# A 2048-wide hybrid network on one core: joints without a meeting, a shared softplus, and seven steps of each RW pair moved

## The chip, the core and the metric

The kernel runs on one core of a Trainium2 chip. The time is the device time of one execution in microseconds (us), for all layers of the network from the inputs in HBM to the output in HBM. Lower is better.

## What is computed

256 tokens of width 2048, with 16 learned ones in front in the first block (so 272 positions there), go through two blocks. The first has an even layer (convolution mixer "ab") and an odd layer, whose mixer is shown, each followed by a gated feed-forward part of width 5632. The second has one layer with three mixers side by side (an SSD, an HGRN and an RGLRU recurrence), again with a feed-forward part, and a last norm. All is float32.

```python
def mixer_cd(h, w_in, gla_w2, gla_b, ...):
    z = h @ w_in
    z_gla, z_rw = z[..., :GLA_COLS], z[..., GLA_COLS:]
    q, k, v, go, glr = jnp.split(z_gla.astype(jnp.float32), _splits(GLA_SIZES), axis=-1)
    log_a = jax.nn.log_sigmoid(glr @ gla_w2.astype(jnp.float32) + gla_b) / GLA_GATE_NORM
...
def rwkv7_scan(r, w, k, v, kk, a):
    """RWKV-7 state recurrence. All (B,L,H,N). State S (B,H,N_v,N_k):
    S_t = S_{t-1} (diag(w_t) - kk_t^T (a_t*kk_t)) + v_t^T k_t ; y_t = S_t r_t."""
...
for i in range(DEPTH):
    hn = rmsnorm(h, norm_mix[i])
...
    h = h + mix.astype(h.dtype)
    h = h + conv_ffn(rmsnorm(h, norm_ffn[i]), ffn_w_up[i], ffn_dw[i], ffn_w_down[i]).astype(h.dtype)
```

## The kernel before

**Weight products.** Every dense product is made of tiles of 128 outputs by 272 (later 256 or 258) positions. Weights come in parts of 8 k tiles (128 x 1024 numbers, one DMA of 512 KB on SP's queue into `raw`). ACT rounds a part to `w_hi` (L321), DVE subtracts to get the rest `w_lo` (L327), and PE makes three matmuls of each k tile: `w_hi` by the high part of the activations, `w_hi` by the low part, `w_lo` by the high part (L359 to L361 inside loops, L443 to L445 in the phases spoken of here). A ring of four parts lies between the engines. A norm is a column factor `norm_mix` and, per token, the reciprocal root of the mean of squares; the squares are summed on PE (L553), the root is made by ACT (L571).

**Phases.** "ab", the feed-forward part twice (`up..`, `down..`, loops on the device), "mid", the feed-forward part twice, "two", its feed-forward part, the end. At the joint of the first feed-forward part and "mid" all engines meet (`meet`, "ffn0"); then `norm_scalar` and `norm_vector` make the normalised `xm_hi`, `xm_lo` (L588, L584), and PE starts on "mid" when the first of them is there.

**"mid"** is a phase of jobs (an output tile each: glr, q, k, v and go for GLA, then the RW tiles, then the output products "o" and "y" over the concatenated results). GLA is four heads of chunked gated attention. RW is 16 heads of 64, treated in eight pairs. Each pair has an edge (16 first positions; `edge_vector`, `edge_scalar`, `edge_tensor`) and a body of two tiles of 128 positions (tt = 1, 2; `body_*`), and two pairs overlap in lanes 0 and 1. A body tile goes through the steps x (chunk products), masks m and y, powers p2, p4, p8 of a triangular matrix, y4, y8, z1, w, gh and fe on PE, with a step of the same name and an underscore for the DVE or ACT operations that follow it: z1_ copies (L1321), t16 is ACT's copy (L1444), t32 is DVE's subtraction (L1324), gh_ is ACT's copy (L1447), fe_ is a block of DVE copies and additions (L1331 to L1342). After tile 2 follow s6, s7, s8 (the states of later chunks, one addition each, L1279), `out`, `y`, `sums`, `centred`, `squared`, `squares`, `log` and the gated `end`. `keys` (L1200, L1202), `gates` (PE, L1483), `rates`, `norm`, `cum`, `decays` (ACT, L1393 to L1398), `bonus` and `ready` (DVE, L1226 to L1234) belong to the edge.

**What sets the order.** Each engine runs its own program in order. In "mid" every such step has a position, counted in weight parts: `rw_start(p)` + the number in `EDGE_AT` or `BODY_AT`, where `rw_start(p)` is 58.1 + 6p, and 0.125 is one k tile. PE's steps are put between k tiles. On DVE and ACT the steps of all threads (two edges, two bodies, GLA, the concatenation `cd_*`) are sorted by position, and a step at position x comes behind the rounding or splitting and the tile work of all parts below the whole number in x. The RW tile work comes at every second part: ACT copies the result with the factor `ommu` (L1772), DVE adds the shifted tap (L1793). Waits are on counters of finished steps (BODY_V, BODY_S, BODY_T and so on).

**The concatenation** for "o": ACT copies the two GLA groups at `CD_AT` = o + 0.2, DVE subtracts at +0.01 (L1730). **"two"** starts with dt: softplus by `log1p_vector` (L1833 to L1848) on 16 x 256 numbers, one with heads as rows; later the same function on 128 x 8 numbers for RGLRU's lambda. Between them DVE makes convolutions (L2163) and low parts (L2175) on which PE waits.

Of the kernel before, what the change touches and what calls it, by code (L numbers as in the profile page):

```python
# [2851 lines left out]
```

## Time and profile before

| what | before |
| --- | --- |
| median of 3 runs (lowest, highest) | 3615.66 us (3605.95, 3620.56) |
| profiled execution | 3620.43 us |
| its span | 3618.7 us |
| DVE busy | 2314.1 us (64%) |
| ACT busy | 1849.2 us (51%) |
| "mid" | about 1171 to 1945 us |
| its eight RW pairs | 1430 to 1890 us, a pair every 55.35 us |
| start of "two" | about 2724 us |

The span is that of the profiled execution; what lies around it is 1.7 us. Busy times are sums over operations, so two engines may be busy at once, and the busy time of an engine tells nothing of its place in the chain of waits.

### The profile page before, as it was taken

The page shows a single profiled execution, that of the slowest core. Times are in us where ns is not written, and L with a number is a line of the kernel's source. Part 1 is how long each engine was busy: PE and PEld are TensorE (multiplying, and loading weights), DVE is VectorE, ACT ScalarE, POOL GpSimd, SP SyncE. Part 2 cuts the span into 40 slices and gives each one's busy share as a digit, 9 for nine tenths or more (in the row PEclk, how much of TensorE's full clock was granted, in tenths as well). Part 3 has the DMA queues.
Part 4 walks back from the last instruction along what each step waited for, and adds up shares of the span by engine and source line. Part 5 has one row for each costly group of instructions (what it writes and reads, how often), then busy time and mean ns, then how long its engine had stood idle before and what let it go on. Part 6 is the DMA issues. An engine that isn't in the chain of part 4 may idle for free.

```text
span 3618.7 us, 76714 instructions
## 1 busy us (share of the span) xinstructions
PE 3510.9 (97%) x29352; PEld 3434.0 (95%) x29352; DVE 2314.1 (64%) x3501; ACT 1849.2 (51%) x2670; POOL 323.5 (9%) x363
## 2 busy tenths in 40 slices
PE   8999999999999998999899999999997999999998
PEld 7999999999999998888889999999997999999998
DVE  5786666556665535666656666677668658666555
ACT  4775555444444534444435555444565465574443
POOL 2881100000001000000004000000131000000000
PEclk9999999999999999999999999999999999999999
DMA  5665566666656543212125666766564665566664
GB/s 160 177 178 165 163 176 172 177 185 176 181 167 175 157 125 99 65 54 59 53 82 170 179 176 182 201 179 184 171 189 133 172 165 147 152 164 187 187 186 140
DMA packets 1103744, 561.77 MB, mean 155 GB/s; under 512 B 23044, under 2 KB 1101462, under 8 KB 1103526
## 3 DMA queue, kind: packets, MB, share of 16 engines
q1 hardware_dynamic: 1102309, 554.58, 54.5%
q8 instruction: 143, 2.34, 0.3%
q0 software_dynamic: 624, 2.13, 0.2%
q10 hardware_dynamic: 608, 2.23, 0.2%
q14 instruction: 60, 0.48, 0.0%
HBM read 556.77 MB, written 2.10 MB: 154 GB/s over the span
## 4 chain that ended last, share of the span: by engine, by line
issue 64%; PE 25%; DVE 4%; POOLq 3%; ACT 2%; DVEq 2%; SPq 1%; POOL 0%; DMA 0%; ACTq 0%
PE ps L359 5%; PE ps L361 5%; PE ps L360 5%; PE ps L443 3%; PE ps L444 3%; PE ps L445 3%; POOLq L489 2%; DVEq L679 1%; POOLq L940 1%; DVE w_lo L327 1%; ACT w_hi L321 1%; DVE arena L682 1%; SPq L2527 0%; ACT arena L643 0%; ACT L647 0%
## 5 line engine op out<-in xcount | busy, mean ns | idle before, releaser
L327 DVE TENSOR_TENSOR w_lo<-raw,w_hi 128x1024 fp32r<-128x1024 f32 (+1 forms) x1136 | 1341.6, 1197 | 732.0 <-ACT w_hi L321 723.6
L321 ACT ACTIVATE w_hi<-raw 128x1024 fp32r<-128x1024 f32 (+1 forms) x1136 | 1133.4, 1014 | 482.5 <-PE ps L445 267.5
L359 PE MATMUL ps<-x_hi,w_hi 128*128 128x272 f32 (+1 forms) x2816 | 804.1, 286 | 1.6 <-DVE w_lo L327 1.6
L360 PE MATMUL ps<-x_lo,w_hi 128*128 128x272 f32 (+1 forms) x2816 | 802.8, 285 | 0.0
L361 PE MATMUL ps<-x_hi,w_lo 128*128 128x272 f32 (+1 forms) x2816 | 802.8, 285 | 0.0
L443 PE MATMUL ps<-x_hi,w_hi 128*128 128x256 f32 (+2 forms) x2512 | 716.4, 285 | 28.1 <-DVE w_lo L327 10.6
L444 PE MATMUL ps<-x_lo,w_hi 128*128 128x256 f32 (+2 forms) x2512 | 710.2, 283 | 0.0
L445 PE MATMUL ps<-x_hi,w_lo 128*128 128x256 f32 (+2 forms) x2512 | 710.1, 283 | 0.0
L359 PEld LDWEIGHTS ps<-x_hi,w_hi 128*128 128x128 f32 x2816 | 533.8, 190 | 3.6 <-DVE w_lo L327 3.2
L361 PEld LDWEIGHTS ps<-x_hi,w_lo 128*128 128x128 f32 x2816 | 533.8, 190 | 0.0
L360 PEld LDWEIGHTS ps<-x_lo,w_hi 128*128 128x128 f32 x2816 | 533.8, 190 | 0.0
L443 PEld LDWEIGHTS ps<-x_hi,w_hi 128*128 128x128 f32 (+1 forms) x2512 | 477.0, 190 | 32.0 <-issue 18.2
L445 PEld LDWEIGHTS ps<-x_hi,w_lo 128*128 128x128 f32 (+1 forms) x2512 | 476.0, 189 | 0.3
L444 PEld LDWEIGHTS ps<-x_lo,w_hi 128*128 128x128 f32 (+1 forms) x2512 | 474.7, 189 | 0.5
L359 PE MATMUL ps<-hid_hi,w_hi 128*128 128x272 f32 (+1 forms) x1408 | 397.1, 282 | 1.5 <-DVE w_lo L327 1.5
L360 PE MATMUL ps<-hid_lo,w_hi 128*128 128x272 f32 (+1 forms) x1408 | 396.4, 282 | 0.0
L361 PE MATMUL ps<-hid_hi,w_lo 128*128 128x272 f32 (+1 forms) x1408 | 396.4, 282 | 0.0
L443 PE MATMUL ps<-xm_hi,w_hi 128*128 128x272 f32 (+2 forms) x944 | 290.8, 308 | 11.3 <-DVE xm_lo L584 5.3
L643 ACT ACTIVATE arena<-arena,vec 128x272 f32<-128x272 f32 (+1 forms) x176 | 91.1, 518 | 379.2 <-DVE arena L678 379.2
L682 DVE SCALAR_TENSOR_TENSOR arena<-arena,vec 128x271 f32<-128x271 f32 (+1 forms) x352 | 173.6, 493 | 171.8 <-ACT arena L643 141.8
L445 PE MATMUL ps<-xm_hi,w_lo 128*128 128x272 f32 (+2 forms) x944 | 275.8, 292 | 0.0
L444 PE MATMUL ps<-xm_lo,w_hi 128*128 128x272 f32 (+2 forms) x944 | 275.3, 292 | 0.0
(553 smaller groups left out, 5383.5 us busy)
## 6 DMA issues: line engine op xcount, KB each, us to landing
raw<-ffn_w_up SPq DMA_DIRECT2D x352, 512.0 KB, 4.5
raw<-w_in SPq DMA_DIRECT2D x232, 512.0 KB, 3.8
raw<-cd_w_in SPq DMA_DIRECT2D x100, 512.0 KB, 3.8
raw<-ffn_w_down SPq DMA_DIRECT2D x128, 384.0 KB, 3.5
raw<-ab_w_in SPq DMA_DIRECT2D x80, 512.0 KB, 3.8
raw<-ffn_w_down SPq DMA_DIRECT2D x128, 320.0 KB, 3.3
raw<-w_out SPq DMA_DIRECT2D x48, 512.0 KB, 4.2
raw<-ab_w_out SPq DMA_DIRECT2D x32, 512.0 KB, 4.0
```

The lines of the kernel that those rows point to most:

```text
L321: nc.scalar.activation(w_hi[:, j % SLOTS, 0:kt], raw[:, j % RING, 0:kt], ACT.Copy).then_inc(rounded, 1)
L327: nc.vector.tensor_tensor(w_lo[:, j % SLOTS, 0:kt], raw[:, j % RING, 0:kt], w_hi[:, j % SLOTS, 0:kt].bitcast(F32), ALU.subtract).then_inc( ...
L359: nc.tensor.matmul(acc, w_hi[:, j % SLOTS, k, 0:w], mh, start=first, stop=False)
L360: nc.tensor.matmul(acc, w_hi[:, j % SLOTS, k, 0:w], ml, start=False, stop=False)
L361: last = nc.tensor.matmul(acc, w_lo[:, j % SLOTS, k, 0:w], mh, start=False, stop=end)
L443: nc.tensor.matmul(acc, w_hi[:, j % SLOTS, k, 0:w], mh, start=(k0 + k == 0), stop=False)
L444: nc.tensor.matmul(acc, w_hi[:, j % SLOTS, k, 0:w], ml, start=False, stop=False)
L445: last = nc.tensor.matmul(acc, w_lo[:, j % SLOTS, k, 0:w], mh, start=False, stop=(k0 + k == kt - 1))
L489: pool.drain()
L643: nc.scalar.activation((f_gate if is_gate else f_val)[:, s, 0:w], f_raw[:, u % 2, 0:w], ACT.Copy, scale=ffn_tap(layer, f, 2, is_gate, i, s ...
L679: dve.drain()
L682: mm = nc.vector.scalar_tensor_tensor(out=dst[:, s, back:w], in0=raw_[:, 0:w - back], scalar=ffn_tap(layer, f, 2 - back, is_gate, i, s), i ...
```

## The change

1. **Feed-forward to "mid".** The meeting is gone. In the last feed-forward loop ACT writes `xm_hi` = h x `norm_mix` and DVE `xm_lo` tile by tile, without the root. PE starts glr at once, sums the squares after two parts. ACT makes the root in SBUF (`m_root`), and DVE multiplies every result of "mid" by it. DVE also takes over from ACT the copies of q, k, v, glr and the factor `ommu` of the RW tiles, so an RW tile is three operations on DVE and none on ACT.
2. **GLA's end.** The eight multiplications by the gate go from positions 56 and 57 to 59.1 and 60.4, half of those before them one part later; `keys` goes from -0.53 to -0.27.
3. **Concatenation.** ACT copies the GLA groups 1.15 parts earlier, DVE subtracts them separately.
4. **"two".** dt is turned to tokens as rows; one `log1p_vector` on 128 x 40 numbers serves dt (32 columns) and lambda (8), and the result is turned back for the running sum.
5. **RW steps.** Of tile 1 z1, w, gh, fe and x, of tile 2 w, gh and fe, and s7 and s8 go back by one to three k tiles.

```diff
@@ last feed-forward loop: ACT, then DVE
+                    nc.scalar.activation(tile_of(xm_hi, u // 2, i, 2), tile_of(h, u // 2, i, 2), ACT.Copy,
+                                         scale=col("norm_mix", i * 2 + (DK + u // 2))).then_inc(norm_hi[2], 1)
...
+            dve.wait_ge(norm_hi[2], i * 2 + (s + 1))
+            nc.vector.scalar_tensor_tensor(out=tile_of(xm_lo, s, i, 2), in0=tile_of(h, s, i, 2), scalar=col("norm_mix", i * 2 + (DK + s)),
+                                           in1=tile_of(xm_hi, s, i, 2).bitcast(F32), op0=ALU.mult, op1=ALU.subtract).then_inc(norm_lo[2], 1)
@@ GLA's end
         for u in range(2):
+            if u:
+                yield GLA_END + 4
             nc.vector.tensor_tensor(o_gla[:, u::2], o_gla[:, u::2], g_x, ALU.mult)
...
-                yield GLA_END + 4 + k // 4
+                yield GLA_END + (7.1, 8.4)[k // 4]
@@ tables of RW
-    EDGE_AT = dict(keys=-0.53, gates=0.02, rates=0.72, norm=0.72, ln=0.72, cum=0.72, decays=2, bonus=0.87, bonusP=2, ready=2,
+    EDGE_AT = dict(keys=-0.27, gates=0.02, rates=0.72, norm=0.72, ln=0.72, cum=0.72, decays=2, bonus=0.87, bonusP=2, ready=2,
...
-                  y41=7.2, y81=7.71, diag=7.2, y8_1=7.71, z11=7.71, z1_1=7.71, t161=7.71, w1=7.71, t321=7.71, gh1=7.93,
-                  gh_1=7.93, fe1=7.93, fe_1=7.93, x2=8.84, m2=8.84, y2=8.84, tok2=9.49, p22=9.7, p2_2=9.7, p42=9.91, p4_2=10.64,
-                  q42=9.91, p82=10.64, p8_2=10.83, y42=10.64, y82=10.83, y8_2=10.83, z12=11.22, z1_2=11.22, t162=11.22, w2=11.22,
-                  t322=11.22, gh2=11.46, gh_2=11.46, fe2=11.46, fe_2=11.46, s6=12.63, s6_=12.63, s7=12.63, s7_=12.63, s8=12.78,
-                  s8_=12.78, out=13.16, y=13.16, sums=13.76, centred=13.76, squared=14.01, squares=14.01, log=14.01, gate=17.21,
+                  y41=7.2, y81=7.71, diag=7.2, y8_1=7.71, z11=7.84, z1_1=7.84, t161=7.84, w1=7.97, t321=7.97, gh1=8.2,
+                  gh_1=8.2, fe1=8.33, fe_1=8.33, x2=8.97, m2=8.97, y2=8.97, tok2=9.49, p22=9.7, p2_2=9.7, p42=9.91, p4_2=10.64,
+                  q42=9.91, p82=10.64, p8_2=10.83, y42=10.64, y82=10.83, y8_2=10.83, z12=11.22, z1_2=11.22, t162=11.22, w2=11.35,
+                  t322=11.35, gh2=11.59, gh_2=11.59, fe2=11.72, fe_2=11.72, s6=12.63, s6_=12.63, s7=12.76, s7_=12.76, s8=12.9,
+                  s8_=12.9, out=13.16, y=13.16, sums=13.76, centred=13.76, squared=14.01, squares=14.01, log=14.01, gate=17.21,
@@ concatenation
-    CD_AT = MID_PARTS["o"] + 0.2
+    CD_AT, CD_LOW = MID_PARTS["o"] - 0.95, (MID_PARTS["o"] - 0.94, MID_PARTS["o"] - 0.03)
@@ "mid" on ACT
-                nc.scalar.activation(z, acc, ACT.Copy, scale=ommu[:, tile:tile + 1]).then_inc(z_tap, 1)
@@ "mid" on DVE
-                dve.wait_ge(z_tap, t + 1)
+                p, m = (t - 2) // 3, (t - 2) % 3
+                result_ready(dve, ph["mid"], 0, u)
+                nc.vector.tensor_tensor(acc[:, 0:T], acc[:, 0:T], m_root[:], ALU.mult)
...
+                dve.drain()
+                nc.vector.tensor_scalar(z, acc[:, 0:T], ommu[:, tile:tile + 1], None, ALU.mult)
+                dve.drain()
@@ "two" on DVE
-        log1p_vector(dve, c_e, c_s, c_s2, c_log, step)
...
+        log1p_vector(dve, sp_e, sp_s, sp_s2, sp_log, step)
...
-        dve.wait_ge(lru_s, LRU_S["lambda"])
-        log1p_vector(dve, l_lam[:, 0], l_lam[:, 1], l_lam[:, 2], l_lam[:, 3])
@@ the programs of the engines
-            meet(act, "ffn0")
-            norm_scalar(act, 2, 0, True, "down01", hi=xm_hi)
             mid_scalar(act)
...
-            meet(dve, "ffn0")
-            norm_vector(dve, 2, 0, lambda k: col("norm_mix", DK + k), hi=xm_hi, lo=xm_lo)
             mid_vector(dve)
```

Lines of the changed kernel are shifted: 321 is 322, 327 is 328, 1279 is 1290, 1321 is 1332, 1331 is 1342, 1447 is 1458, 1453 and 1455 are 1464 and 1466, 1483 is 1494, and the RW tile is L1810, L1818, L1820.

**The first place** is ACT in an RW pair, at tile 1 of the body in lane 1, from the tile's copy (L1772, before) or the rounding of a part to the copy gh_. Before:

```order
L1772 ACTIVATE arena<-ps,ommu 128x272 [waits rw_body0_tensor,multiplied]
L1447 ACTIVATE arena<-ps 128x256 [waits rw_body1_tensor]
L1393 ACTIVATE arena<-arena 128x272 [waits rw_edge0_vector]
L1394 ACTIVATE arena<-arena 128x272
L1395 ACTIVATE arena<-arena 128x272
L1396 ACTIVATE arena<-arena 128x8
L1398 ACTIVATE arena<-arena 128x272
L1450 ACTIVATE arena<-arena 128x258 [waits rw_body0_vector]
L1453 ACT_TABLE_LOAD
L1453 ACTIVATE arena<-ps,eps 128x258 [waits rw_body0_tensor]
L1455 ACT_TABLE_LOAD
L1455 ACTIVATE arena<-arena 128x258
```

Now:

```order
L322 ACTIVATE w_hi<-raw 128x1024 [waits multiplied,loaded2]
L1404 ACTIVATE arena<-arena 128x272 [waits rw_edge0_vector]
L1405 ACTIVATE arena<-arena 128x272
L1406 ACTIVATE arena<-arena 128x272
L1407 ACTIVATE arena<-arena 128x8
L1409 ACTIVATE arena<-arena 128x272
L1461 ACTIVATE arena<-arena 128x258 [waits rw_body0_vector]
L1464 ACT_TABLE_LOAD
L1464 ACTIVATE arena<-ps,eps 128x258 [waits rw_body0_tensor]
L1466 ACT_TABLE_LOAD
L1466 ACTIVATE arena<-arena 128x258
L1458 ACTIVATE arena<-ps 128x256 [waits rw_body1_tensor]
```

The copy gh_ (L1447, now L1458) stood ahead of the decays and the log part; it now stands behind both, and the tile's copy is gone.

**The second place** is DVE at tile 1 of the body in lane 0, from the copy z1_ on. Before (the `ready` block, L1226 to L1234, follows behind the fe block):

```order
L1321 COPY arena<-ps 128x256 [waits rw_body0_tensor]
L1324 TENSOR_TENSOR arena<-arena,ps 128x256 [waits rw_body0_tensor]
L1357 SCALAR_TENSOR_TENSOR arena<-ps,arena 128x258 [waits rw_body1_tensor]
L327 TENSOR_TENSOR w_lo<-raw,w_hi 128x1024 [waits rounded]
L1793 SCALAR_TENSOR_TENSOR arena<-ps,vec,arena 128x271 [waits z_tap]
L1331 COPY arena<-ps 128x192 [waits rw_body0_tensor]
L1333 COPY arena<-ps 128x64
L1337 TENSOR_TENSOR arena<-arena,ps 64x3x64
L1340 TENSOR_TENSOR arena<-arena,ps 64x64
L1337 TENSOR_TENSOR arena<-arena,ps 64x3x64
L1340 TENSOR_TENSOR arena<-arena,ps 64x64
L1341 COPY arena<-ps 128x128
```

Now:

```order
L1332 COPY arena<-ps 128x256 [waits rw_body0_tensor]
L328 TENSOR_TENSOR w_lo<-raw,w_hi 128x1024 [waits rounded]
L1810 TENSOR_TENSOR ps<-ps,m_root 128x272 [waits multiplied]
L1818 TENSOR_SCALAR arena<-ps,ommu 128x272 [waits rw_body1_tensor]
L1820 SCALAR_TENSOR_TENSOR arena<-ps,vec,arena 128x271
L1335 TENSOR_TENSOR arena<-arena,ps 128x256 [waits rw_body0_tensor]
L1237 TENSOR_TENSOR arena<-arena 128x272 [waits rw_edge1_scalar]
L1238 TENSOR_TENSOR arena<-arena 128x272
L1239 TENSOR_TENSOR arena<-arena 128x272
L1241 TENSOR_TENSOR arena<-arena 128x272
L1242 TENSOR_TENSOR arena<-arena 128x272
L1243 TENSOR_TENSOR arena<-arena 128x272
```

The fe block (L1331, now L1342) follows one row behind the last row shown, the `ready` block's seventh; t32 (L1324, now L1335) has come behind the split and the three operations of the RW tile.

**The third place** is DVE from s6 to s8 of tile 2 in lane 1 (L1279, now L1290). Before:

```order
L1279 TENSOR_TENSOR arena<-arena,ps 128x64 [waits rw_body1_tensor] x2
L1205 TENSOR_SCALAR arena<-ps 128x240 [waits rw_edge1_scalar]
L1206 TENSOR_SCALAR arena<-ps 128x32
L1209 SCALAR_TENSOR_TENSOR arena<-seg,arena 128x272 [waits seg_made]
L1210 TENSOR_SCALAR arena<-arena,vec,omka 128x272
L1212 TENSOR_TENSOR arena<-arena 128x272
L1213 TENSOR_TENSOR arena<-arena 128x16
L1215 TENSOR_TENSOR arena<-arena 128x256
L1216 TENSOR_TENSOR arena<-arena 128x272
L1279 TENSOR_TENSOR arena<-arena,ps 128x64 [waits rw_body1_tensor]
L1295 COPY arena<-ps 128x256 [waits rw_body0_tensor]
L1296 TENSOR_TENSOR arena<-arena,ps 128x256
```

Now (from the fifth row of the norm and cum block, L1216 to L1227, on; s6 stands ahead of that block, alone):

```order
L1223 TENSOR_TENSOR arena<-arena 128x272
L1224 TENSOR_TENSOR arena<-arena 128x16
L1226 TENSOR_TENSOR arena<-arena 128x256
L1227 TENSOR_TENSOR arena<-arena 128x272
L1290 TENSOR_TENSOR arena<-arena,ps 128x64 [waits rw_body1_tensor]
L1306 COPY arena<-ps 128x256 [waits rw_body0_tensor]
L1307 TENSOR_TENSOR arena<-arena,ps 128x256
L1230 TENSOR_TENSOR arena<-arena 128x272 [waits rw_edge1_scalar]
L1232 SCALAR_TENSOR_TENSOR arena<-arena,vec 128x272
L1233 TENSOR_TENSOR arena<-arena 128x272
L328 TENSOR_TENSOR w_lo<-raw,w_hi 128x1024 [waits rounded]
L1290 TENSOR_TENSOR arena<-arena,ps 128x64 [waits rw_body1_tensor]
```

Before, s7 stood with s6 (the row with x2) and s8 behind the cum block. Now s7 stands behind that block, and s8 behind q4 (L1306, L1307), three more operations and a split.

On PE, between the fe products of tile 2 (L1654 to L1657) and the gates (L1483) stood the products x1 of the next pair and four k tiles; now x1 stands ahead of gh2, and two k tiles are left there.

## Rows read from the trace of the kernel before

**Rows 1.** Page, busy time of the engines, share of the span, instructions

```profile
PE 3510.9 (97%) x29352; PEld 3434.0 (95%) x29352; DVE 2314.1 (64%) x3501; ACT 1849.2 (51%) x2670; POOL 323.5 (9%) x363
```

**Rows 2.** Waits of PE: who releases it, us in total, times, longest

```profile
PE ps L1462 <- DVE arena L1321: 9.0, 16, 0.6
PE ps L1644 <- ACT arena L1447: 7.6, 16, 0.5
PE ps L443 <- DVE x_lo L2175: 7.1, 1, 7.1
...
PE ps L1483 <- DVE arena L1202: 6.5, 1, 6.5
PE ps L443 <- DVE xm_lo L584: 5.3, 1, 5.3
PE ps L443 <- DVE xm_lo L1730: 5.2, 1, 5.2
...
PE ps L553 <- POOLq L492: 4.0, 2, 2.0
```

**Rows 3.** Stretches: length; busy and count on PE, PEld, DVE, ACT, POOL; PEclk, DMA, GB/s

```profile
1168.00:1176.00 8.00, 0.82 (x3) 0.30 (x2) 5.06 (x11) 4.21 (x6) 3.02 (x5) 0.76 0.61 171
1176.00:1184.00 8.00, 7.38 (x38) 4.50 (x39) 7.91 (x13) 4.51 (x5) 0.00 (x0) 0.60 0.32 92
...
1402.00:1412.00 10.00, 10.00 (x57) 9.11 (x57) 6.09 (x15) 6.93 (x10) 0.00 (x0) 0.72 0.21 55
1505.00:1560.00 55.00, 51.64 (x518) 47.00 (x516) 35.50 (x91) 24.06 (x52) 0.00 (x0) 1.00 0.22 59
...
2724.00:2766.00 42.00, 26.35 (x197) 25.19 (x195) 35.62 (x86) 19.43 (x33) 3.63 (x4) 0.88 0.41 113
```

**Rows 4.** Timeline of PE: start, duration, operation; products, gates, out

```profile
1392.25 0.29 PE L443 MATMUL ps<-xm_hi,w_hi 128*128 128x272 f32 x1
...
1392.62 0.29 PE L443 MATMUL ps<-xm_hi,w_hi 128*128 128x272 f32 x1
...
1543.30 0.57 PE L1483 MATMUL ps<-arena,pair_ones 128*128 128x240 f32 x2
...
1552.22 1.00 PE L1677 MATMUL ps<-arena 64*64 64x32 f32 x14
```

**Rows 5.** DVE by form, 2727 to 2767.3 us: busy us, mean ns of one, idle before

```profile
L1844 DVE TENSOR_TENSOR arena<-arena 16x256 f32<-16x256 f32 x8 | 3.3, 410 | 0.3
L1846 DVE TENSOR_SCALAR arena<-arena 16x256 f32<-16x256 f32 x8 | 2.3, 282 | 0.6
...
L1835 DVE RECIPROCAL arena<-arena 16x256 f32<-16x256 f32 x1 | 1.7, 1742 | 0.1
```

**Rows 6.** Timeline of DVE in "two": first and last of the 128x8 chain

```profile
2761.47 0.16 DVE L1833 TENSOR_SCALAR lam_at<-lam_at 128x8 f32<-128x8 f32 x1
...
2767.14 0.17 DVE L2208 TENSOR_SCALAR lam_at<-lam_at 128x8 f32<-128x8 f32 x1
```

**Rows 7.** Timeline of ACT: table load and exponential of the log part

```profile
1567.35 1.28 ACT L1455 ACT_TABLE_LOAD   x1
1568.64 0.42 ACT L1455 ACTIVATE arena<-arena 128x258 f32<-128x258 f32 x1
```

**Rows 8.** Timeline of DVE: first and last of the ready block

```profile
1512.44 0.44 DVE L1226 TENSOR_TENSOR arena<-arena 128x272 f32<-128x272 f32 x1
...
1514.72 0.43 DVE L1234 TENSOR_TENSOR work<-ps,arena 128x272 f32<-128x272 f32 x1
```

**Rows 9.** Timeline of DVE: fe block, keys, split, s8

```profile
1540.01 0.36 DVE L1331 COPY arena<-ps 128x192 f32<-128x192 f32 x1 [2.68 <-PE ps L1657]
...
1542.18 0.44 DVE L1202 TENSOR_TENSOR arena<-arena 128x272 f32<-128x272 f32 x1
...
1545.40 1.23 DVE L327 TENSOR_TENSOR w_lo<-raw,w_hi 128x1024 fp32r<-128x1024 f32 x1
...
1551.39 0.21 DVE L1279 TENSOR_TENSOR arena<-arena,ps 128x64 f32<-128x64 f32 x1
```

More of the change, by code:

```diff
@@ L200, in build @@
     spare, _ = place("spare", [P, 2048], F32, x_off + 8 * DK * SEQ)
+    m_root, _ = place("m_root", [P, T], F32, x_off + 8 * DK * T + 4 * (1024 + T))
     lam_at, _ = place("lam_at", [P, 40])
@@ L294, in settle @@
         eng.sem_inc(passed, 1)
-    MEETINGS = order("ffn0", "out")
+    MEETINGS = order("out")
     def load_phase(sp, p, between=None):
@@ L708, in add @@
         def add(i, u):
-            if u == 2 and layer and f:
-                low_input(i, 0)
+            if u == 2 and f:
+                (low_input if layer else low_mid)(i, 0)
             if u % 2:
@@ L1716, in cd_scalar @@
             if g == 0:
-                result_ready(act, ph["mid"], 0, MID["o"] - 1)
+                act.wait_ge(multiplied, ph["mid"].base + ph["mid"].first[MID["o"] - 1] + 1 + SLOTS)
                 act.wait_ge(gla_v, GLA_V["end"])
@@ L1991, in work @@
                 result_out(act, "two", 0, u)
-                nc.scalar.activation(c_e, c_dt, ACT.Abs, bias=small[:, 0:1])
-                nc.scalar.activation(l_lam[:, 0], cols("rglru_lambda_2", CW), ACT.Abs)
-                act.drain()
-                nc.scalar.activation(c_e, c_e, ACT.Exp, scale=-1.0).then_inc(ssd_s, 1)
-                nc.scalar.activation(l_lam[:, 0], l_lam[:, 0], ACT.Exp, scale=-1.0).then_inc(lru_s, 1)
+                nc.scalar.activation(c_pre, c_dt, ACT.Identity, bias=small[:, 0:1]).then_inc(ssd_s, 1)
+                nc.scalar.activation(sp_e[:, ROWS_SP:], cols("rglru_lambda_2", CW), ACT.Abs)
+                nc.scalar.activation(sp_x[:, ROWS_SP:], cols("rglru_lambda_2", CW), ACT.Copy, scale=-1.0)
                 return
@@ L2017, in two_scalar @@
         done = lambda ins: ins.then_inc(ssd_s, 1)
+        upto(3)
+        act.wait_ge(ssd_t, SSD_T["dt_turned"])
+        nc.scalar.activation(sp_e[:, 0:ROWS_SP], ps[:, 5, 0:ROWS_SP], ACT.Abs)
+        nc.scalar.activation(sp_x[:, 0:ROWS_SP], ps[:, 5, 0:ROWS_SP], ACT.Copy)
+        act.drain()
+        done(nc.scalar.activation(sp_e, sp_e, ACT.Exp, scale=-1.0))
         upto(16)
@@ L2384, in two_tensor @@
         two_roots_tensor(pe)
+        upto(3.5)
+        pe.wait_ge(ssd_s, SSD_S["dt_x"])
+        for j in range(TOKT):
+            mm = nc.tensor.transpose(ps[:, 5, j * SH:(j + 1) * SH], c_pre[:, j * P:(j + 1) * P], ident[0:SH, 0:SH])
+        done(mm)
+        upto(12)
+        pe.wait_ge(ssd_v, SSD_V["dt_tok"])
+        for j in range(TOKT):
+            mm = nc.tensor.transpose(ps[0:SH, 6, j * P:(j + 1) * P], c_tok[:, 1, j], ident[:])
+        done(mm)
         upto(17)
         pe.wait_ge(ssd_s, SSD_S["to_end"])
-        for n, src in enumerate((c_cum, c_dt, c_dec)):
+        for n, src in enumerate((c_cum, c_dec)):
             for j in range(TOKT):
@@ L2835, in _ @@
             sum_squares(pool, "down01", 0)
-            for name in MEETINGS:
-                meet(pool, name)
-                if name in behind:
-                    behind[name]()
+            phases_out(pool, "mid")
+            mid_pool(pool)
+            level_pool(pool)
+            sum_two(pool)
+            two_pool(pool)
+            meet(pool, "out")
 def kernel(**inputs):
```

101 lines of the change are left out of this document (53 added, 48 removed).

## The prediction

> **What bounds the kernel now.** I read the busy times first: TensorE (PE) works 3510.9 us of the 3618.7 [rows 1], so this is a kernel of weight products with small holes, and a change can win only what the holes hold (some 95 us in all), or open new ones. Next the waits of PE by releaser [rows 2], which show where the holes lie. Five lie at joints of stages: 5.3 us on `xm_lo` L584 and 2.0 us on the meeting (POOLq L492) where the feed-forward block ends and "mid" begins, 6.5 us on L1202 at the end of GLA, 5.2 us on `xm_lo` L1730 before the concatenated product, 7.1 us on `x_lo` L2175 near the start of "two". The others repeat in each RW pair and are small: up to 0.6 us at L1462 (16 times) and 0.5 at L1644 (16). Then the stretches [rows 3]: the joints cost twice, since the granted clock is 0.60 and 0.72 in the stretches behind two of them, while one pair's stretch, 55 us, has PE busy 51.64 us at clock 1.00, VectorE (DVE) 35.50 and ScalarE (ACT) 24.06. So inside a pair DVE and ACT have room on average; what counts there is the order in which they serve PE.
>
> **The joints: what is gained.** The stretch 1168 to 1184 has PE busy 0.82 + 7.38 us: 7.8 idle. Its 38 matmuls of the second half take 7.38 us; a k tile of three matmuls takes 0.37 us at full clock (1392.25 to 1392.62, [rows 4]), so 38 would take 4.7: 2.7 more. The change lets PE start on unnormalised `xm_hi` and `xm_lo`, so both go, less about 0.5 us for the last tile's low part: **-10 us**. The tile work that makes them (16 ACT copies, 16 DVE operations of some 0.5 us) lies in the last feed-forward loop, beside PE; if that cover were gone it would cost up to 8. GLA's end: 6.5 us idle and, from 57 matmuls in 10.0 us at clock 0.72 against 7.1, 2.9: 9.4. Moving eight multiplications behind keys and gates takes away the wait for `keys`, but the same work then stands before x0 and m0 and new copies by DVE stand ahead of it; I take half, **-5** (1 to 10). Before the concatenated product: 5.2 idle, and for the clock behind it 2.4, less than at GLA's end as the gap is shorter: 7.6 together, less 1.3 for a DVE subtraction of `g1` that now stands in a running RW chain and 0.5 for the other: **-5.8** (3 to 7.6). In "two" DVE is busy nearly without break from 2727 to 2767 and PE idles 15.7 of 42 us [rows 3]. The chain on 16x256 is 8 x (0.41 + 0.28) + 1.74 + seven single operations of about 0.36, 9.8 us, 11.7 with the gaps between them, the one on 128x8 runs from 2761.47 to 2767.31, 5.8 us [rows 5, 6]; both become one chain of the small kind on 128x40, 24 steps of 0.25 us, 6.3 with its end. Of the 11.2 us saved I put 9.7 on the path, and 2.5 of lowered clock: **-12** (8 to 14). Sum of the joints **-33** (22 to 43).
>
> **The RW pairs: what is lost.** SP's queue keeps its order, on POOL one load waits for other semaphores, and no moved step issues a DMA. z11 (65.81 to 65.94) passes nothing: 0. Moving a step by one to three k tiles gives its waits 0.37 us of weight products each; that is as long as the gaps it aims at. But a step's position also ranks it in the queues of DVE and ACT, whose own large steps (rounding, splitting, the tile of an even part) stand at whole positions, and several moves cross one.
> (a) *w1, gh1, fe1 of tile 1.* For the first pair `rw_start` is 58.1: t321 moves from 65.81 to 66.07, so past 66; gh_1 and fe_1 go from 66.03 to 66.3 and 66.43, so past `decays` and `ready` of the next pair (66.1) and `log` of the last one (66.11). On ACT the copy for gh stood ahead of the five exponentials and the log part; now behind (the second place of the order). The log part is a table load 1.28, Ln, another load 1.28, Exp 0.42 [rows 7], Ln being of Exp's size. PE now comes with the squares, two k tiles (0.75), then gh, so it has 0.75 + 0.25 + 0.37 us for what ACT needs about 3 us for. On DVE t32 and the fe block stand behind the split (1.23), three tile operations (like L1226, L1200 and a tap: 0.43 + 0.36 + 0.5) and the `ready` block, seven operations from 1512.44 to 1515.15, 2.7 us [rows 8], and x2's masks behind one more split. Walking PE's order against these I get gaps of 1.8 us at squares, 1.75 at fe and 0.2 at x2, against about 1.4 us of gaps before: 2.4 per pair. With its edges: 1.2 + 6 x 2.4 + 0.8 = **+16**.
> (b) *gh2, fe2 behind the next pair's x1.* At 11.59 + 58.1 = 69.69 gh2 passes x1 of the next pair, 5.5 + 64.1 = 69.6; t322 passes the last pair's end block (69.35), four operations of DVE. Before, DVE took the fe block as fe2 ended and keys behind it, 1540.01 to 1542.62 [rows 9], and PE had x1 and four k tiles as cover and reached the gates at 1543.30 [rows 4], 0.7 us later. Now x1 comes ahead of gh2, and between fe2 and the gates stand two k tiles, 0.75 us, against 2.62: a gap of 1.9, and 0.85 at x1, whose `ready` isn't in time, less the 0.5 that gh2's wait gives back: 2.3 per pair, 1.5 + 6 x 2.3 + 0.3 = **+15.5**.
> (c) *s7, s8.* These are one 0.22 us addition each on DVE, and `out` on PE waits for the last. Before, s8 is done at 1551.6, 9 us behind keys [rows 9]. Now s7 stands behind the norm and cum block (2.65 us), s8 at position 12.9 + 58.1 = 71.0 behind q4 and the bonus (0.8 + 1.3) and a split (1.15); with the masks (2.8), a split, the three tile operations (1.45 with their drains) DVE is busy for 12.0 us from keys on, while PE reaches `out` 8.9 us after the gates (1543.30 to 1552.22, [rows 4]): **+3.1** per pair, 6 x 3.1 + 2 = **+20.5**.
> Sum **+52**. The bounds: 35, if half of (a) and (b) is hidden by waits that are there already, and 62, if the copies that ACT loses and DVE gains (0.8 us more of DVE for each of three tiles per pair) are on the path as well.
>
> A term that no row prices is the clock behind new gaps of about 2 us. From below it is 0: the gaps of 0.5 us leave the clock at 1.00 over whole pairs [rows 3]. From above, each pair loses what the joint at GLA's end lost, 2.9 us, 8 times: 23. The gaps of 5 to 7 us all lowered it, and these are nearer to the small ones in length but come in threes; I take a third, **+8**.
>
> In all -33 + 52 + 8 = **+27 us**: 3620.43 of the profiled execution becomes 3647.5. That execution lies 4.8 above the median of the runs, 3615.66, so the median becomes **3643**.
>
> One rule speaks to (a). In the trace the load takes 1.28 us and the following ACTIVATE starts 0.01 us after it (1567.35 to 1568.64, [rows 7]). The Trainium skill, "ScalarE: Activation LUTs", section "What ACT_TABLE_LOAD costs", adds a drain of some 1.38 us to each switch, 2.66 in all; by it the two loads ahead of the gh copy would cost 2.8 us more per pair, an estimate of about +19 us over seven pairs on top of (a). The trace speaks against it: no such drain shows there, so the sum leaves it out.
>
> **Rivals.** *Hidden crossings, faster.* The moves do what their size says: every gap at the moved steps (four per pair of 0.5 to 0.6, [rows 2]) shrinks by a k tile, 8 x 4 x 0.37 = 12 us, and what crosses in the queues finds room in DVE's 19.5 and ACT's 31 idle us of a pair. Then 3615.7 - 33 - 12, about 3570. It decides by exposure: below about 2 us of gaps opened per pair the kernel is faster by over 0.5% (18 us; about what a measurement of this kernel can tell from no change). For it speaks the low share of DVE; against it that `out` alone needs 3.1 us more by a chain without a break.
> *Half of it, no change.* If PE's gaps overlap (a wait at squares lets the fe block run ahead, a late `out` gives the log part its time), the 52 become about 30 and the clock stays: 3616.
> *The clock falls in every pair*: 23 instead of 8 and the upper 62: 3668. The joints' stretches speak for it, the length of the gaps against.
> *The change doesn't do what it says at the joints* (PE waits for `xm_lo` or the new chain anyway): I count it into the ends of the -33.
>
> **Numbers.** The forecast has 0.47 (its own range 3628 to 3657), half of it 0.23, the clock 0.17, hidden crossings 0.13. Faster by over 0.5% (under 3597.6): the last, 0.13. Within 0.5% (to 3633.7): 0.23 and the low end of the forecast's, 0.26. Slower 0.61. The range leaves out the hidden crossings and 0.05 above: 3602 to 3672.
>
> **What would show it.** The order of the waits: new large entries for the squares and fe products released by ACT's gh copy and DVE, for the gates product (L1483 before) released by keys, and for `out` released by the s8 addition, 2 to 3 us each, seven or eight times; a pair of some 63 us instead of 55; the entries for L584, L1730, L1202 and the meeting gone or under 1.5 us. If the pairs stay under 57 us I am wrong about the queues, and if "two" still has 15 us of idle PE, about the chain.

## The result and the profile after

The changed kernel takes **3669.3 us** (median; 3665.9 to 3670.0), the kernel before beside it 3613.6 us. The ratio is **1.0145**, with a 95% interval of 1.0127 to 1.0163, so 46 to 59 us slower, where 27 were forecast. The time lies in the range, near its upper end, and on the forecast side, with twice the loss.

The page of the changed kernel, busy times (columns as in [rows 1]):

```profile
PE 3544.2 (97%) x29354; PEld 3459.3 (94%) x29354; DVE 2333.7 (64%) x3550; ACT 1834.7 (50%) x2641; POOL 325.0 (9%) x363
```

PE does the same work and is busy 33 us longer than in [rows 1]. Its waits (who releases it, us in total, times, longest) tell where it newly stands idle, to be read against [rows 2]:

```profile
PE ps L1688 <- DVE arena L1290: 15.6, 8, 2.2
PE ps L1494 <- DVE arena L1213: 12.7, 7, 1.9
PE ps L1697 <- ACT arena L1461: 9.9, 7, 1.6
...
PE ps L1655 <- ACT arena L1458: 7.7, 6, 1.3
...
PE ps L2422 <- DVE arena L2225: 4.2, 1, 4.2
PE ps L554 <- POOLq L493: 4.0, 2, 2.0
...
PE ps L1473 <- DVE arena L1332: 3.0, 16, 0.2
...
PE ps L1512 <- DVE arena L1245: 2.6, 1, 2.6
```

Gone from the list are L584, L1730, L2175 and the 6.5 us for `keys` of [rows 2]; the wait of two norms' sums for POOL (L554, L553 before) is as it was. In place of the joints stand `out` (L1688) waiting for s8, 15.6 us, the gates (L1494) waiting for `keys`, 12.7, the squares (L1697), 9.9, and fe (L1655), 7.7 in six gaps. The first gates' gap is split up: 1.6 at L1494, 2.6 at x0 (L1512) for `ready`. In "two" the turning of dt (L2422) waits once, 4.2 us, for the new chain.

For the balance I cut the execution at four events on PE: the second norm's sums, the second pair's gates, the eighth pair's gates, the third norm's sums. The stretches between them, before and after (length; PE busy and count; PEld, DVE, ACT, POOL; PEclk; DMA; GB/s):

```profile
1170.60:1435.90 265.30, 250.23 (x1895) 235.70 (x1896) 128.06 (x183) 117.09 (x163) 2.74 (x7) 0.95 0.48 131
1435.90:1766.30 330.40, 309.23 (x3067) 281.79 (x3066) 209.19 (x536) 142.79 (x301) 0.00 (x0) 0.99 0.22 59
1766.30:1947.10 180.80, 165.69 (x1515) 157.02 (x1513) 114.01 (x233) 82.94 (x147) 23.26 (x17) 0.98 0.35 101
```

```profile
1173.60:1421.60 248.00, 239.15 (x1849) 228.28 (x1848) 130.62 (x198) 103.90 (x134) 2.07 (x6) 0.98 0.51 138
1421.60:1815.10 393.50, 344.54 (x3066) 308.02 (x3064) 225.56 (x570) 134.63 (x281) 0.00 (x0) 0.91 0.18 49
1815.10:2006.80 191.70, 174.06 (x1513) 163.94 (x1513) 115.79 (x239) 81.71 (x145) 23.26 (x17) 0.95 0.33 95
2787.40:2829.40 42.00, 34.30 (x273) 33.13 (x273) 36.50 (x79) 24.61 (x39) 2.10 (x2) 0.96 0.59 164
```

The fourth row of after is the stretch of "two" that answers to 2724 to 2766 in [rows 3] (DVE's second convolution result comes at 2787.9 for 2724.5). The first stretch, with the joint and GLA's end, is 17.3 us shorter, and the norm's sums before it begin 3.0 later, behind two parts of glr that now come first. The pairs take 393.5 us in place of 330.4, **+63**. The last stretch, which holds the tail of the pairs and the concatenated product, takes 10.9 more. The rest, from 1947.1 to the last norm at 3603.2 and from 2006.8 to 3648.6, is 14.3 shorter. Together +45.3, as the two spans (3618.7 and 3664.1) say.

The 63 us have two parts, both readable in the rows: PE is busy 344.54 us in place of 309.23 for the same 3066 matmuls, which is the clock (0.91 for 0.99), **35**; and it stands idle 49.0 in place of 21.2, **28**. One pair, of 67.9 us, shows where (timeline of PE, the rows with idle time before them):

```profile
1615.12 0.83 PE L1494 MATMUL ps<-arena,pair_ones 128*128 128x240 f32 x2 [1.84 <-DVE arena L1213]
...
1624.73 0.44 PE L1574 MATMUL ps<-arena 128*128 128x64 f32 x2 [0.37 <-DVE arena L1290]
...
1628.17 3.15 PE L1688 MATMUL ps<-arena 64*64 64x32 f32 x32 [2.18 <-DVE arena L1290]
...
1641.73 0.70 PE L1697 MATMUL ps<-arena,pair_ones 128*128 128x258 f32 x2 [1.57 <-ACT arena L1461]
...
1645.57 0.43 PE L1655 MATMUL ps<-arena 128*64 128x128 f32 x2 [1.32 <-ACT arena L1458]
```

```profile
1629.00:1636.00 7.00, 6.94 (x43) 6.74 (x42) 1.94 (x3) 0.55 (x2) 0.00 (x0) 0.51 0.29 77
1636.00:1673.00 37.00, 32.82 (x323) 28.99 (x323) 22.63 (x60) 13.83 (x31) 0.00 (x0) 1.00 0.22 58
1673.00:1677.00 4.00, 4.00 (x21) 3.59 (x21) 0.00 (x0) 0.00 (x0) 0.00 (x0) 0.57 0.00 0
```

The gates have 1.84 us, out 2.18, the squares 1.57, fe 1.32. Behind the gap at out PE is busy throughout, and for seven microseconds the granted clock is at the lower of its two levels (PEclk 0.51, 1.2 GHz for 2.4), with two shorter such stretches, behind the gates and at 1673, at half speed too. In [rows 3] the clock of a whole pair was 1.00.

### The profile page after: what moved, and what is told of

Same layout as the page of the kernel before. It is cut to its first block, busy times and chain, and to the rows that moved or that the text cites. A ratio compares the mean times of both kernels' runs of the same rounds, so it can differ in the third digit from the quotient of the medians.

```text
span 3664.1 us, 76799 instructions
## 1 busy us (share of the span) xinstructions
PE 3544.2 (97%) x29354; PEld 3459.3 (94%) x29354; DVE 2333.7 (64%) x3550; ACT 1834.7 (50%) x2641; POOL 325.0 (9%) x363
## 4 chain that ended last, share of the span: by engine, by line
issue 82%; PE 10%; POOLq 4%; DVE 1%; SPq 1%; POOL 1%; ACT 0%; DVEq 0%; DMA 0%; ACTq 0%
PE ps L444 3%; PE ps L446 3%; PE ps L445 3%; POOLq L490 2%; POOLq L949 1%; POOLq L514 1%; SPq L2566 0%; DVE w_lo L328 0%; POOL side L517 0%; DVE arena L2198 0%; PE ps L2447 0%; SPq L310 0%; POOLq L2706 0%; DVE arena L589 0%; PE ps L2465 0%
## 5 line engine op out<-in xcount | busy, mean ns | idle before, releaser
L444 PEld LDWEIGHTS ps<-x_hi,w_hi 128*128 128x128 f32 (+1 forms) x2512 | 475.8, 189 | 16.9 <-issue 10.9
L444 PE MATMUL ps<-xm_hi,w_hi 128*128 128x272 f32 (+2 forms) x944 | 301.2, 319 | 0.0
## 6 DMA issues: line engine op xcount, KB each, us to landing
raw<-ffn_w_down SPq DMA_DIRECT2D x128, 384.0 KB, 3.5
```

Of the source, the lines that this page charges most:

```text
L444: nc.tensor.matmul(acc, w_hi[:, j % SLOTS, k, 0:w], mh, start=(k0 + k == 0), stop=False)
```

## The experiments

Every run was made beside the kernel before on the same chip; its median there was 3620.6 to 3623.2 us, so medians are compared within a few us. Single executions of one kernel spread over up to 42 us. Where it matters I therefore read the stretch of the pairs in the profiled execution too (from the second to the eighth gates), which leaves out what scatters elsewhere; it is one execution of each.

### The table alone, and its three groups

**e1** is the changed kernel with all of `BODY_AT` as before (keys and every joint stay changed). **e2**, **e3** and **e4** each put one group of the moves back in:

```diff
 # e2: tile 1
-z11=7.71, z1_1=7.71, t161=7.71, w1=7.71, t321=7.71, gh1=7.93, gh_1=7.93, fe1=7.93, fe_1=7.93, x2=8.84, m2=8.84, y2=8.84
+z11=7.84, z1_1=7.84, t161=7.84, w1=7.97, t321=7.97, gh1=8.2, gh_1=8.2, fe1=8.33, fe_1=8.33, x2=8.97, m2=8.97, y2=8.97
 # e3: tile 2
-w2=11.22, t322=11.22, gh2=11.46, gh_2=11.46, fe2=11.46, fe_2=11.46
+w2=11.35, t322=11.35, gh2=11.59, gh_2=11.59, fe2=11.72, fe_2=11.72
 # e4: s7 and s8
-s7=12.63, s7_=12.63, s8=12.78, s8_=12.78
+s7=12.76, s7_=12.76, s8=12.9, s8_=12.9
```

> The changed kernel with the old numbers of all RW steps (BODY_AT as before; keys and the joints stay changed). Theory: the whole loss comes from the moved steps' rank in the queues of DVE and ACT (gaps of 1.3 to 2.2 us, and the clock that falls behind them), and by the landmarks the joints gained 14 us up to the second gates and 15 in two: 3580 to 3590, gates every 55 to 57 us, clock 1.00 in the pairs. Rival: the extra work of DVE (three operations per RW tile in place of one) opens the gaps: then 3640 or more, pairs above 62 us, and the gaps at gates and out stay near 2 us.

> As e1, and of the moves only those of tile 1 (z1, w, gh, fe, x2 and their DVE and ACT steps). Theory: gaps at squares 1.6 us and at fe 1.3 us in each pair and nothing at gates and out, clock 1.00 behind them: e1 + 10 to 18 us. Rival (the clock falls behind any gap over 1 us): e1 + 30 us or more.

> As e1, and of the moves only those of tile 2 (w, gh, fe). Theory: a gap of 1.9 us at the gates and x1 ahead of gh2, half clock for 3 to 7 us in each pair: e1 + 25 to 45 us. Rival (gap without the clock): e1 + 12 to 16 us.

> As e1, and of the moves only s7 and s8, half a microsecond of DVE work per pair. Theory: out waits 2 to 3 us for s8 in each pair and half clock for nearly 7 us follows: e1 + 30 to 45 us. Rival (out waits because the gates were late already, so the move alone costs little): e1 + under 10 us.

| run | median us | ratio to before (interval) | pairs' stretch | over e1, median |
| --- | --- | --- | --- | --- |
| e1, old table | 3588.5 | 0.9918 (0.9892 to 0.9945) | 333.8 | |
| e2, tile 1 | 3608.1 | 0.9974 (0.9949 to 0.9998) | 352.3 | +19.6 |
| e3, tile 2 | 3615.1 | 0.9979 (0.9963 to 0.9994) | 351.6 | +26.6 |
| e4, s7 and s8 | 3624.6 | 1.0018 (0.9997 to 1.0038) | 356.7 | +36.1 |
| all (the change) | 3669.3 | 1.0145 (1.0127 to 1.0163) | 393.5 | +80.8 |

The joints alone make the kernel 33 us faster (20 to 39 by the interval), and the moved steps cost 81, of which the three groups make up 82 one by one. That these sums meet so closely is in part chance, since each median is uncertain by several us. The stretches of the pairs say the same: 18.5, 17.8 and 22.9 us over e1, together 59, for 60 in the change. The rival of e1, DVE's extra work, is out: with three operations per RW tile in place of one, a pair takes 55.9 us for 55.35. The stretches of the pairs (columns as above), e1, e2, e3 and e4:

```profile
1421.50:1755.30 333.80, 309.61 (x3066) 281.72 (x3066) 226.36 (x572) 135.22 (x282) 0.00 (x0) 0.99 0.21 58
1755.30:1928.70 173.40, 163.16 (x1514) 154.89 (x1512) 115.82 (x237) 82.02 (x145) 23.26 (x17) 1.00 0.36 105
```

```profile
1434.20:1786.50 352.30, 319.93 (x3066) 288.83 (x3066) 226.02 (x573) 134.64 (x281) 0.00 (x0) 0.97 0.20 55
```

```profile
1426.00:1777.60 351.60, 320.46 (x3065) 289.43 (x3065) 226.13 (x571) 135.31 (x281) 0.00 (x0) 0.97 0.20 55
```

```profile
1420.80:1777.50 356.70, 323.70 (x3067) 293.78 (x3066) 227.06 (x573) 135.30 (x281) 0.00 (x0) 0.96 0.20 54
```

Against e1's 309.6 us busy and 24.2 idle, tile 1 adds 8 us of idle time and 10 of clock, tile 2 adds 7 and 11, s7 and s8 9 and 14. The three amounts of clock add up to 35 us, which is what all groups together lose in the change, and those of idle time to 24 for 25. The large gaps of each group are those that its own order gives (waits of PE from 1440 to 1880, e2, e3, e4):

```profile
PE ps L1655 <- ACT arena L1458: 11.8, 14, 1.3
PE ps L1697 <- ACT arena L1461: 9.9, 7, 1.6
```

```profile
PE ps L1494 <- DVE arena L1213: 11.1, 6, 1.9
```

```profile
PE ps L1688 <- DVE arena L1290: 15.2, 7, 2.2
```

In e2 seven of the fourteen waits at L1655 are the large ones of tile 1; the others are tile 2's and were there before. In e4 five of the seven gaps at out lie in the stretch of the pairs.

Moving two additions of 0.2 us per pair costs 36 us. The texts of e3 and e4 held; in e2 the gaps are as expected and the median lies 2 us above, but the clock was to stay at 1.00, and it does so only in two of the six pairs, of 57.8 us; three others take 59 to 61 at 0.92 to 0.97.

### Later, but with the order kept

**e6** takes e3's positions and moves the neighbours along:

```diff
-x1=5.5, ... gate=17.21, end=17.25
+x1=5.75, ... gate=17.36, end=17.4
```

> As e3 (the tile 2 moves alone, to the same positions), but with x1 of the next pair at 5.75 in place of 5.5 and gate and end at 17.36 and 17.4, so that x1 again follows gh2 and fe2 on PE, and t32 again stands ahead of the last pair's end block on DVE. Theory: the rank is what costs, so nearly all of e3's loss goes: e1 + 0 to 6 us, the gates' gap under 0.5 us. Rival (three k tiles later is too late in itself, since the gates then have two k tiles of cover in place of four): e1 + 15 us or more.

Measured: 3593.1 us, ratio 0.9922 (0.9892 to 0.9952), so e1 + 4.5 where e3 was e1 + 26.6. The stretch of the pairs is e1's again, though gh2 and fe2 are one and two k tiles later than in e1:

```profile
1428.50:1761.60 333.10, 310.63 (x3066) 281.48 (x3065) 227.09 (x573) 135.64 (x283) 0.00 (x0) 0.99 0.22 58
```

For tile 2 it is the rank that costs, not the later position. For tile 1's group and for s7 and s8 no such run was made.

### Later, short of any crossing

**e7** is e1 with z11, z1_1, t161 at 7.84 and w1, t321 at 7.88 (65.98). **e8** adds, for PE alone, w2 11.35, fe2 11.59 and x1 5.65. **e10** adds s7, s7_ at 12.7.

> As e1, with z1 of tile 1 one k tile later (7.84) and w and t32 of tile 1 two (7.88, position 65.98, short of 66), so nothing changes its rank on DVE or ACT. Theory: the wait of w for the copy of z1 (0.56 us) shrinks by a k tile, 0.37 us: gates every 55.5 us in place of 55.9, e1 - 3 us. Rival: the gap moves to the next step and nothing is won: e1, 55.9 us.

> As e7, and of tile 2 only PE's steps one k tile later (w 11.35, fe 11.59) and x1 at 5.65, so that PE keeps its order; the DVE and ACT steps keep their old numbers. Theory: two more of the small gaps (z1 to w, gh to fe) shrink by 0.37 us each, and the gates, 0.7 us behind keys before, lose one k tile of cover without a gap: 54.8 to 55.2 us per pair, e1 - 6 to - 9 us. Rival: gates wait again: 55.9 us or more.

> As e8, and s7 one k tile later (12.70, position 70.80, still short of the cum block at 70.82, so its rank stays). Theory: the gap between s6 and s7 shrinks too, 54.7 to 55.0 us per pair, 3 us less than e8. Rival: the norm block waits with it and the next step is late: as e8.

| run | median us | ratio (interval) | pairs' stretch |
| --- | --- | --- | --- |
| e7 | 3586.6 | 0.9917 (0.9887 to 0.9948) | 332.3 |
| e8 | 3586.9 | 0.9910 (0.9878 to 0.9942) | 330.0 |
| e10 | 3584.8 | 0.9912 (0.9894 to 0.9931) | 328.9 |

The stretches fall in the expected direction, by 1.5, 2.3 and 1.1 us, less than the 3 us that e7 and e10 each hoped for, and the medians cannot tell the four apart; e8's median was to lie 6 to 9 us under e1 and lies 1.6 under it. In e8 the gates, with three k tiles of cover in place of four, don't wait; a pair of e8 takes 55.2 to 55.6 us where the clock holds. So the idea of the moves, more cover for the short waits, is sound and worth about 5 us in all, by one profiled execution of each; what spoilt it were the crossings. e1, e7, e8 and e10 all beat both kernels, by 0.8 to 0.9% against before.

### Useless products in the gaps

The larger part of the loss is the clock, so the next question was whether idle PE lowers it. **e5** puts products that nobody reads ahead of out's wait in the changed kernel; **e9** also ahead of the gates' and fe's waits; **e11** and **e12** do it in e4 and e3, where a pair has a single large gap. The loops around the last two are left out here (in e9 both are in a helper).

```diff
 # e5 and e11 (18 of them in e11)
             yield at("out")
+            if p < 5:
+                other = 1 - bank("mid", ph["mid"].parts[int(at("out"))][0])
+                for _ in range(16):
+                    nc.tensor.matmul(ps[:, other, T:512], xm_hi[:, 0, 0:P], xm_hi[:, 1, 0:512 - T], start=True, stop=True)
             vector("s8")
 # e9 (14 of them, 1 < p < 7) and e12 (15 of them, 1 < p)
+                nc.tensor.matmul(ps[:, X, 0:240], xm_hi[:, 0, 0:P], xm_hi[:, 1, 0:240], start=True, stop=True)
             vector("keys")
 # e9, 9 of them, tile 1, p < 6
+                nc.tensor.matmul(ps[:, B, 0:240], xm_hi[:, 0, 0:P], xm_hi[:, 1, 0:240], start=True, stop=True)
                 scalar(f"gh{tt}")
```

> The changed kernel, with 16 useless products of 240 columns (fp32r, about 0.11 us each, into columns that nobody reads) on PE ahead of out's wait for s8, in the first five pairs. Nothing is due earlier by them, so out starts when it did. Theory: the granted clock falls behind the gap because PE stood idle; with the gap filled the seven microseconds at 0.50 behind out become 1.00, 3.4 us per pair, 5 pairs: 17 us less than the changed kernel (about 3652). Rival (the clock falls from the small products of out, or from something outside PE): no change, 3669, and the stretch at 0.50 stays.

> As e5, and useless products also ahead of the gates' wait for keys (14, pairs 2 to 6) and ahead of fe's wait for the gh copy at tile 1 (9, pairs 0 to 5). No gap over 1.6 us is left in the pairs (that at squares stays). Sums over the stretch from the second to the eighth gates: the changed kernel loses 35 us there to the clock and e5 22. Theory: idle PE is what lowers the clock, so under 10 us are lost and the gates come every 62 to 64 us in the filled pairs. Rival (filling gaps does not keep the clock, e5's difference was chance): 25 us or more.

> As e4 (only s7 and s8 moved: one large gap per pair, at out), with 18 useless products ahead of out's wait in pairs 0 to 4. e4 lost 15 us to the clock between the second and the eighth gates. Theory (the idle of this gap lowers the clock): under 5 us lost there, pairs of 57.7 us in place of 59.7, e4 - 10 us. Rival (the clock behind out falls with a longer pair or with out's own small products, filled or not): 12 to 15 us lost, pairs of 59.7 us.

> As e3 (only tile 2's steps moved: one large gap per pair, at the gates), with 15 useless products ahead of the gates' wait from pair 2 on. e3 lost 12 us to the clock in that stretch. Theory: under 4 us lost, pairs of 57.2 us in place of 59, e3 - 8 us. Rival: 10 us or more lost, pairs of 59 us.

| run | median us | against | pairs' stretch |
| --- | --- | --- | --- |
| e5 | 3665.6 (3645.6 to 3678.8) | the change, 3669.3 | 380.9 (393.5) |
| e9 | 3656.5 (3646.6 to 3669.9) | the change, 3669.3 | 384.0 (393.5) |
| e11 | 3613.5 (3599.6 to 3617.8) | e4, 3624.6 | 346.1 (356.7) |
| e12 | 3607.1 (3592.0 to 3614.9) | e3, 3615.1 | 347.4 (351.6) |

In e11 the place is easy to see. A pair of e4 and one of e11, each 13 us from the gates to out, the five behind out, and the rest:

```profile
1595.00:1608.00 13.00, 10.56 (x89) 9.48 (x87) 11.32 (x27) 7.41 (x13) 0.00 (x0) 1.00 0.15 42
1608.00:1613.00 5.00, 4.94 (x37) 4.79 (x36) 1.25 (x3) 0.55 (x2) 0.00 (x0) 0.66 0.38 104
1613.00:1655.00 42.00, 38.88 (x402) 35.03 (x401) 26.17 (x70) 15.29 (x33) 0.00 (x0) 1.00 0.19 51
```

```profile
1590.00:1603.00 13.00, 12.57 (x106) 11.51 (x105) 11.40 (x27) 7.42 (x13) 0.00 (x0) 1.00 0.15 40
1603.00:1608.00 5.00, 4.83 (x48) 4.49 (x46) 2.01 (x4) 0.55 (x2) 0.00 (x0) 1.00 0.41 108
1608.00:1648.00 40.00, 36.99 (x387) 33.33 (x387) 24.92 (x68) 15.29 (x33) 0.00 (x0) 1.00 0.20 54
```

And out's row on PE, in e4 and in e11 with the useless products ahead of it:

```profile
1607.03 2.29 PE L1688 MATMUL ps<-arena 64*64 64x32 f32 x32 [2.19 <-DVE arena L1290]
```

```profile
1599.75 2.17 PE L1683 MATMUL ps<-xm_hi 128*128 128x240 f32 x18
1602.11 2.29 PE L1692 MATMUL ps<-arena 64*64 64x32 f32 x32 [0.18 <-DVE arena L1290]
```

out starts 11.4 us behind the gates either way (1595.6 and 1590.7); only PE is not idle before it. Behind it the clock is 1.00 where it was 0.66, with 48 matmuls in five us for 37. Over the pairs' stretch, e11 and e12:

```profile
1420.30:1766.40 346.10, 323.18 (x3156) 293.63 (x3155) 227.01 (x573) 135.32 (x281) 0.00 (x0) 0.99 0.21 56
```

```profile
L1683 PE MATMUL ps<-xm_hi 128*128 128x240 f32 x90 | 10.9, 274 | 0.0
```

```profile
1420.50:1767.90 347.40, 321.66 (x3157) 291.71 (x3156) 226.50 (x573) 135.30 (x282) 0.00 (x0) 1.00 0.21 56
```

The 90 useless products take 10.9 us, 0.12 each, so the others are busy 312.3 us, against 323.7 in e4 and 309.6 in e1: 11 of the 14 us of clock come back. In e12 (90 of them, 11 us at the same price) it is 310.8 against e3's 320.5, 10 of 11. **A kernel became faster by doing work that nobody needs**: by 11 us in e11 and 8 in e12 by the medians, 10.6 and 4.2 in the stretch. For e12 this is the weaker finding, since the intervals of the two ratios overlap (0.9932 to 0.9977 and 0.9963 to 0.9994). There the products start only 0.7 us into the gap, as they too stand behind the wait for the fe block (L1353), and end behind `keys`: in one pair PE goes 2.5 us without useful work ahead of the gates, for 1.84 in e3. A filled pair of each, of 60.0 and 60.1 us where the others take 58.1 and 58.2, still had a slow stretch (0.97), and so had e11's last, of 59.6, as e1's last has too.

In the changed kernel itself, with four gaps a pair, the effect is partial: e5 wins 12.6 us in the stretch, where 17 were expected, and nothing that its median could tell; e9 leaves the wait at the squares and wins 9.5 there and 12.8 in the median. Per pair e9 still shows three to four us at 0.50 behind out. Both texts for e5 and e9 missed: the loss to the clock in the stretch, 35 us over e1, went to 23 and 19 (341.84 and 353.38 us busy, less 80 and 204 useless products at 0.12, against 309.6), neither cleared nor left. In e9 some of the products run at half clock themselves: the 14 ahead of the gates at 1610.31 take 3.0 us, and these gates come 3.5 us after the last weight product in place of 1.84. Why a filled gap behind other, smaller gaps still lets the clock fall stays open.

That the moved steps alone, in the kernel before, would cost the same was not tried. Nor was moving PE's steps of tile 1 alone past the crossings, with the DVE and ACT steps at their old numbers. By the order of the steps it can't work for gh: ACT's gh copy would stand ahead of the squares' input and wait for products that PE makes behind the squares. This is argued, not run.

## Why the prediction was right, and what was off

**The joints: -33, measured -32.8** (e1 against the kernel before, 3588.5 to 3621.4; 20 to 39 us by the interval). By parts it is right within its bounds. The joint of the feed-forward part and "mid": GLA's first transposes on PE start at 1248.8 before and 1237.6 after, 11.2 us earlier, for 10. GLA's end: 3.1 more up to the second gates, for 5; the 6.5 us at `keys` became 1.6 at the gates, 2.6 at x0 and 1.9 behind it, and the clock there is still low (e1: 0.81 over 36.9 us). The step "the same work then stands before x0 and m0" held and was priced a little low. The concatenated product: 180.8 to 173.4 us in e1, -7.4, for -5.8. "two": over 80 us around the wait (2700 to 2780 before, 2760 to 2840 after) idle time fell from 18.1 to 8.5 us and what the low clock costs from 4.3 to 1.7, so by 12.2 together, for 12. PE idles 7.7 of 42 us at its start, not 15.7 [rows 3], and 4.2 of them at L2422, a wait that I had not named. The stretch behind the third norm scatters by 20 us between runs of the same code (1643.6 to 1663.9), so its length says less than that sum. Against these gains stand 3.4 us in the pairs (333.8 in e1 for 330.4), where DVE has the extra operations; the sum had them only in its upper bound of the pairs' loss.

Two readings of the rows were wrong, and little hangs on them. The holes, "some 95 us in all", are 107.8 by [rows 1]. The 2.0 us put down to the meeting (POOLq L492) are POOL's sum of squares and stayed, 4.0 us in two waits; the meeting's own wait is POOLq L282, 4.9 us in two waits before and 2.4 in one after.

**The gaps of the pairs.** Each of the three places opened as the order said, at the engine and line named, and nothing else of size did. As to size, gates came right (1.9; 1.84 measured), squares 1.8 for 1.57, fe 1.75 for 1.32, x1 0.85 for 0.38, out 3.1 for 2.18. For out both terms of "busy for 12.0 us from keys on, while PE reaches `out` 8.9 us after the gates" were too small. DVE's chain takes from 1614.97, the end of keys, to 1628.11, s8, 13.1 us in all,

```profile
1614.53 0.44 DVE L1213 TENSOR_TENSOR arena<-arena 128x272 f32<-128x272 f32 x1
```

```profile
1621.29 0.22 DVE L1290 TENSOR_TENSOR arena<-arena,ps 128x64 f32<-128x64 f32 x1 [0.80 <-PE ps L1574]
1621.81 0.41 DVE L1216 TENSOR_SCALAR arena<-ps 128x240 f32<-128x240 f32 x1 [0.31 <-ACT arena L1396]
...
1626.76 1.22 DVE L328 TENSOR_TENSOR w_lo<-raw,w_hi 128x1024 fp32r<-128x1024 f32 x1
1627.90 0.21 DVE L1290 TENSOR_TENSOR arena<-arena,ps 128x64 f32<-128x64 f32 x1
```

with waits of 0.8 and 0.3 us for PE and ACT inside. That alone would have made the gap longer. What made it shorter is the second term: PE reaches out 10.9 us behind the gates (1615.12 to 1625.99) for 8.9, since the products behind the gates ran at half clock and s7's own gap (0.37) lies between. In e4, where only s7 and s8 are moved, the chain takes 12.1 us (1594.91 to 1606.97) and PE 9.2, as forecast; there the gates start 0.7 us behind keys, and out waits 2.19.

Idle time of the pairs' stretch is 25 us above e1's, 4.1 per pair where 7.8 were summed (4.9 in the worst pair). Most of the difference is the size of the gaps, 7.3 us at the five places of a full pair for 9.4; the rest lies in the small gaps, which the moves did shorten, as the rival "hidden crossings" held: the copy of z1 (L1332) is waited for 3.0 us in all, for 9.0 [rows 2]. With the last stretch (7.4 us over e1) the term priced at 52 is **32**.

**The clock: +8, measured 46** over e1, 35 in the pairs' stretch and 11 in the last (174.06 us busy for 163.16). This is the term that failed, and it failed beyond its own bound of 23. The step was "these are nearer to the small ones in length but come in threes; I take a third", and the upper bound took one joint's 2.9 us per pair. The runs show that a single gap of about 2 us per pair costs 2 to 3 us of clock behind it in each of the five pairs that follow one (e3: 11 us, e4: 14), and that several gaps in one pair cost no more than their sum: 10 us in e2, 11 and 14, together 35, for 35 in the change. So the gap term and the clock term erred in opposite directions, 20 too high and 38 too low: -33 + 32 + 46 = 45, which is the difference of the two profiled executions; that of the medians is 56. That the time lies in the range is luck: with the clock as measured and the gaps as summed it would have been -33 + 52 + 46 = +65, above the range. Of the rivals, "the clock falls in every pair" (3668, chance 0.17) is what happened, but by a price of its own, not by the upper 62 of the gaps. The pair of "some 63 us" became one of 66 to 68 (the first 59.6).

**The rule on ACT_TABLE_LOAD.** The order of ACT in the change puts both loads ahead of the gh copy, and its timeline has them:

```profile
1641.69 1.28 ACT L1464 ACT_TABLE_LOAD   x1
1642.99 0.48 ACT L1464 ACTIVATE arena<-ps,eps 128x258 f32<-128x258 f32 x1
1643.53 1.28 ACT L1466 ACT_TABLE_LOAD   x1
1644.82 0.42 ACT L1466 ACTIVATE arena<-arena 128x258 f32<-128x258 f32 x1
1645.15 0.36 ACT L1458 ACTIVATE arena<-ps 128x256 f32<-128x256 f32 x1
```

The ACTIVATE behind each load starts 0.01 to 0.02 us after it. The drain of 1.38 us per switch of the Trainium skill, "ScalarE: Activation LUTs", section "What ACT_TABLE_LOAD costs", doesn't show here, and leaving it out of the sum was right: the whole part from the first load to the gh copy takes 3.46 us, of which 2.56 are loads. The same page's table of shared sets, under "Table sets: the hidden batching unit", has Ln and Exp in one set, with one load; here the program carries two.

## What to carry to other kernels

In a program of several in-order engines a step's number does two things: it sets how much other work covers its wait, and it ranks it in every queue it touches. Before moving steps list, per engine, what each one passes; moves that pass nothing gained about 5 us here, and those that passed a rounding, a log part or a neighbour's product cost 81. Price an opened gap of about 2 us on a busy PE at its length and as much again for the clock: in the stretch of the pairs e3's six gaps of 1.85 us, 11.1 in all, went with 11 us of clock, e4's five, 11.0 in all, with 14. And measure such parts one at a time: here -33 and +81 were bundled into one change that looked like a small loss.
